# Two levels of a blockwise score computation: one product per head instead of two, with the keys stored even blocks first

## Chip, cores and metric

The kernel runs on one core of one Trainium2 chip. The time is device microseconds of one execution, as the median of three. All times below that have a place in the run are microseconds from the start of the profiled span.

## What is computed

The program is a decoder of three layers on 256 tokens of width 1024. The first two layers (`first_block`) mix retention and stick-breaking attention and are not touched by the change. The last one (`second_block`) has an HGRN2 mixer with 6 heads of 128 channels beside a small pooling mixer, then an MLP. The part that matters:

```python
def chunk_step(state, inp):            # chunks of 64 tokens
    qb, kb, vb, lfb = inp
    b = jnp.cumsum(lfb, axis=2)        # log forget gates, per channel
    diff = jnp.where(causal, b[:, :, :, None, :] - b[:, :, None, :, :], -jnp.inf)
    scores = jnp.einsum('bhtk,bhsk,bhtsk->bhts', qb, kb, jnp.exp(diff))
    o = (jnp.einsum('bhts,bhsv->bhtv', scores, vb)
         + jnp.einsum('bhtk,bhkv->bhtv', qb * jnp.exp(b), state))
```

Every score between a query t and an earlier key s carries, for each of 128 channels, the product of the forget gates between s and t.

## The kernel before

**Weights.** All weights come as pieces of 1 MB through a ring of four slots (`raw`). SP issues the load of a piece once the piece four before it has been used (`piece_used`). ScalarE rounds each piece to `w_hi` (`convert`, L888), VectorE computes `w_lo` (L1317), and TensorE makes the products with both. The second block's mixer has 17 pieces: f 0 to 2, q 3 to 5, pool 6, v 7 to 9, g 10 to 12, wout 13 to 16. The MLP after it has 32. All matmuls of the program are issued in `mm`, so they all have line L497 in the profile, and tiles tell them apart.

**Scores without a chunk loop.** The kernel does not carry a state. It builds the scores by levels, n = 0 to 6, with blocks of m = 1, 2, 4, ..., 64 rows (`LEVELS`). At level n, a query in an odd block of m rows meets the keys in the even block just ahead of it. After a level, the queries of the odd blocks are multiplied by the forget product of the block ahead (`next_query`, L1734, tile `qp`). The keys of the next level are made in a ring of three buffers (`k_ring`, reached as `k_level(n)`): VectorE multiplies the even blocks by the forget product of the odd block behind them (`next_keys`, L1699, semaphore `k_even`), ScalarE copies the odd blocks (`carry_keys`, L1117, semaphore `k_odd`). A last step, `cross`, joins the two tiles of 128 tokens from `k_cross` (L1696 and L1115).

**The products.** For a level, `pairs` issues 12 fp32 matmuls, one for each of 6 heads and 2 tiles of 128 tokens. The stationary operand is all 128 keys of the tile, even and odd blocks; the moving operand is the 64 queries of the odd blocks. A fp32 matmul appears in the profile as two weight loads and two matmul records. The results stand as 128 x 768 in two of the PSUM banks 4 to 7, alternating by level (`pair_bank`).

**Placing.** Only the blocks on the diagonal are wanted. `put` copies them to `st`: VectorE for levels 0 to 3 with a mask (L1751), ScalarE for levels 4 to 6 (L1132), as 4, 2 and 1 activations of m partitions each. After that `st` and `cross` are multiplied with the values (`slot` "out"), with `placed_act` as the semaphore.

**The order of the work** is written out by hand, by piece k. `PAIR_SLOTS` says where TensorE puts each level between the products of the weight pieces: slot 2k lies in the middle of piece k, slot 2k + 1 behind it. Level 4 is in slot 17, level 5 in slot 18 (middle of piece 9), level 6 in slot 20 (middle of piece 10), cross in slot 21, out in slot 22, the pooling product and the means in slot 23. ScalarE's and VectorE's orders are in the `if k == ...` lists of their blocks. Around the change they are, for ScalarE: `carry_keys(4)`, take piece 8 (L1070), `convert`, `carry_keys(5)`, `put(4)`, `carry_keys(6)`, `put(5)`, take piece 9, `convert`, `put(6)`, take piece 10, `convert`, `put(CROSS)`; for VectorE: `next_keys(4)`, `convert`, `next_query(4)`, `next_keys(5)`, `next_query(5)`, `next_keys(6)`, two pooling windows, `convert`, two windows (L1765), `next_query(6)` (L1730), `pool_means` (L1773, L1776), then the clamp of piece 10 (L1708).

Of the kernel before, what the change touches and what calls it, by code (L numbers as in the profile page):

```python
# [25 lines left out]
ALU = mybir.AluOpType  # L26
ACT = mybir.ActivationFunctionType
X_AXIS = mybir.AxisListType.X

P = 128  # L30
D = 1024
T = 256
TILES = T // P
# [3 lines left out]
RET_H, SB_H, HG_H = 4, 8, 6  # L37
CAUSAL = T + P
SB_SCALE = P ** -0.5
CHUNK = 64  # L40
LEVELS = (1, 2, 4, 8, 16, 32, 64)
# [72 lines left out]
def build(nc, x, w_in, p_ret, p_sb, w_out, w_up, w_down, g_mix, g_mlp, g_final, norm_mix_g_2, w_in_2, pool_w_2,  # L114
# [3 lines left out]
    with ctx:  # L118
# [7 lines left out]
        def place(name, shape, dtype, offset=None):  # L126
            size = int(np.prod(shape[1:])) * mybir.dt.size(dtype)
            if offset is None:
                offset = at[0]
                at[0] += -(-size // 32) * 32  # L130
            assert base + offset + size <= slab_base(nc, 0), name
            return nc.alloc_sbuf_tensor_at(name, shape, dtype, offset=base + offset)
# [30 lines left out]
        later, ones = sq_r[:, 2, :], sq_r[:, 3, :]  # L163
# [59 lines left out]
        k_cross = place("k_cross", [P, HG_H, P], F32)  # L223
# [3 lines left out]
        qp = place("qp", [P, HG_H, T], F32)  # L227
        spans = [hz] + [place(f"span{m}", [P, HG_H, T // m], F32) for m in LEVELS[1:]]
        hv = place("hv", [P, TILES, HG_H * P], F32)
        st = place("st", [P, HG_H * TILES, P], F32)  # L230
# [8 lines left out]
        def sem(name):  # L239
            return ctx.enter_context(nc.semaphore(name))  # L240
# [50 lines left out]
        q_ready, k_even, k_odd, pairs_full, placed_dve, placed_act = (  # L291
            sem(n) for n in ("q_ready", "k_even", "k_odd", "pairs_full", "placed_dve", "placed_act"))
# [15 lines left out]
        def mixer_piece(k):  # L308

            return MIXER[k]  # L310
# [52 lines left out]
        def k_level(n):  # L363

            return hk if n == 0 else k_ring[:, (n - 1) % K_RING]

        def blocks(tile, m, odd):

            return tile.rearrange("p h (b two m) -> p (h b) two m", two=2, m=m)[:, :, odd, :]

        def other(n, odd):

            m = LEVELS[n]
            b = spans[n][:, :, :].rearrange("p h (b two) -> p (h b) two", two=2)[:, :, odd:odd + 1]
            return b.to_broadcast([P, HG_H * T // (2 * m), m])
# [119 lines left out]
        def _(pe):  # L495
# [149 lines left out]
            for L in range(DEPTH):  # L645
# [63 lines left out]
                for k in range(MIX_PIECES):  # L709
                    kind, i = mixer_piece(k)  # L710
                    piece = Place(k, (L, LAYER_PIECES))
                    use = Place(mixer_use(k), (L, LAYER_USES))
                    if kind in ("sbv", "rv"):
# [28 lines left out]
                        elif k > 1:  # L742
                            for t in range(TILES):
                                products(0, t, 0)
                                last = products(0, t, 1)
# [47 lines left out]
            def pairs(kind, i):  # L793

                if kind == "diag":
                    pe.wait_ge(f_k, 2 * (i + 1))
                    pe.wait_ge(silu_done, i + 1)
                    for j in range(4):
                        h, t = 2 * i + j // 2, j % 2
                        c = slice(t * P, (t + 1) * P)  # L800
                        last = mm(ps[:, 4 + i, j * P:(j + 1) * P], hk[:, h, c], hq[:, h, c], True, True)
                elif kind == "level":
                    m = LEVELS[i]
                    o = ps[:, pair_bank(i):pair_bank(i) + 2, :].rearrange("p b c -> p (b c)")
                    if i <= MASKED + 1:
                        pe.wait_ge(placed_dve, i + 2)
                    else:
                        pe.wait_ge(placed_act, i - MASKED - 1)
                    pe.wait_ge(q_ready, DIAGS + i)
                    pe.wait_ge(k_even, i)  # L810
                    pe.wait_ge(k_odd, i)
                    for j in range(HG_H * TILES):
                        tokens = slice((j % 2) * P, (j % 2 + 1) * P)
                        rhs = qp[:, j // 2, tokens].rearrange("p (b two m) -> p b two m", two=2, m=m)[:, :, 1, :]
                        last = mm(o[:, j * CHUNK:(j + 1) * CHUNK].rearrange("p (b m) -> p b m", m=m),
                                  k_level(i)[:, j // 2, tokens], rhs, True, True)
                elif kind == "cross":
                    o = ps[:, pair_bank(CROSS):pair_bank(CROSS) + 2, :].rearrange("p b c -> p (b c)")
                    pe.wait_ge(placed_act, CROSS - MASKED - 1)
                    pe.wait_ge(q_ready, DIAGS + CROSS)  # L820
                    pe.wait_ge(k_even, CROSS)
                    pe.wait_ge(k_odd, CROSS)
                    for h in range(HG_H):
                        last = mm(o[:, h * P:(h + 1) * P], k_cross[:, h, :], qp[:, h, P:T], True, True)
                last.then_inc(pairs_full, 1)
# [28 lines left out]
            for k in range(MIX2_PIECES):  # L854
                kind, i = mixer2_piece(k)
                piece, use = Place(first + k), Place(use0 + k)
                if kind == "v":
                    hi, lo = split_ready(piece)
                    pe.wait_ge(pair_free, use.count(1))
                    for t in range(TILES):  # L860
                        if t == 1:
                            slot(2 * k)
                        for kk in range(KT):
                            w = slice(kk * 256, (kk + 1) * 256)
                            last = three(ps[:, 2 * use.slot(2) + t, 0:256], hT[:, kk, :], t, hi[:, w], lo[:, w],
                                         kk == 0, kk == KT - 1)
# [15 lines left out]
        def _(act):  # L882
# [61 lines left out]
            for L in range(DEPTH):  # L944
# [54 lines left out]
                for k in range(MIX_PIECES):  # L999
                    kind, i = mixer_piece(k)  # L1000
                    piece = Place(k, (L, LAYER_PIECES))
                    use = Place(mixer_use(k), (L, LAYER_USES))
                    if kind in ("sbv", "rv"):
                        if i % 2 == 1:

                            act.wait_ge(piece_used, piece.count(SLOTS + 1))
                            b = ps[:, 2 * use.slot(2), :]
# [10 lines left out]
                    if kind in ("rg", "ga", "gb") and gate_at(kind, i) or (kind, i) == ("psb", 0):  # L1018
# [5 lines left out]
                        o = z if g is None else gates[:, g[0], 2 * g[1]:2 * g[1] + 2, :]  # L1024
# [79 lines left out]
            def carry_keys(n):  # L1104

                if n == 0:
                    act.wait_ge(f_k, HG_H)
                else:
                    act.wait_ge(k_even, n)
                    act.wait_ge(k_odd, n)  # L1110
                if n >= K_RING and n < CROSS - 1:
                    act.wait_ge(pairs_full, DIAGS + n - K_RING + 2)
                m = LEVELS[n]
                if n == CROSS - 1:
                    act.activation(k_cross[:, :, m:P], k_level(n)[:, :, m:P], ACT.Copy).then_inc(k_odd, 1)  # L1115
                else:
                    act.activation(blocks(k_level(n + 1), m, 1), blocks(k_level(n), m, 1), ACT.Copy).then_inc(k_odd, 1)  # L1117

            def put(n):

                act.wait_ge(pairs_full, DIAGS + n + 1)
                o = ps[:, pair_bank(n):pair_bank(n) + 2, :].rearrange("p b c -> p (b c)")[:, 0:HG_H * P]
                if n == CROSS:
                    act.activation(cross[:, :, :], o.rearrange("p (h c) -> p h c", c=P), ACT.Copy).then_inc(placed_act, 1)
                    return
                if n == MASKED:
                    act.wait_ge(placed_dve, DIAGS + MASKED)
                m = LEVELS[n]
                o = o.rearrange("p (j c) -> p j c", c=CHUNK)
                for b in range(CHUNK // m):  # L1130
                    s = slice(2 * m * b, 2 * m * b + m)
                    last = act.activation(st[s, :, 2 * m * b + m:2 * m * (b + 1)], o[s, :, m * b:m * (b + 1)], ACT.Copy)  # L1132
                last.then_inc(placed_act, 1)
# [15 lines left out]
            for k in range(MIX2_PIECES):  # L1149
                kind, i = mixer2_piece(k)  # L1150
# [10 lines left out]
                if k == 11:  # L1161
                    for r in range(DIAGS):
                        act.wait_ge(o_full, r + 1)
                        o = ps[:, 4 + r, :].rearrange("p (h t) -> p h t", h=2)
# [146 lines left out]
        def _(dve):  # L1311
# [113 lines left out]
            for L in range(DEPTH):  # L1425
# [99 lines left out]
                for k in range(MIX_PIECES):  # L1525
                    kind, i = mixer_piece(k)
                    piece = Place(k, (L, LAYER_PIECES))
                    use = Place(mixer_use(k), (L, LAYER_USES))
                    if kind in ("sbv", "rv"):
                        if i % 2 == 1:  # L1530
# [5 lines left out]
                            else:  # L1536
                                b = ps[:, bank:bank + 2, :].rearrange("p t (h c) -> p t h c", h=2)
# [3 lines left out]
                                for t in range(TILES):  # L1541
                                    last = dve.scalar_tensor_tensor(
                                        out=retqkv[:, 2 * (i // 2):2 * (i // 2) + 2, 2 + t, :],
                                        in0=sums[:, t, :].unsqueeze(2).to_broadcast([P, 2, T]), scalar=-1.0 / T,
                                        in1=b[:, t], op0=ALU.mult, op1=ALU.add)
# [40 lines left out]
                    if kind in ("rg", "ga", "gb"):  # L1586

                        n = gate_at(kind, i)
# [94 lines left out]
            def next_keys(n):  # L1683

                if n == 0:
                    dve.wait_ge(f_k, HG_H)
                    dve.wait_ge(f_done, HG_H)
                else:
                    dve.wait_ge(span_done, n)
                    dve.wait_ge(k_even, n)  # L1690
                    dve.wait_ge(k_odd, n)
                if n >= K_RING and n < CROSS - 1:
                    dve.wait_ge(pairs_full, DIAGS + n - K_RING + 2)
                m = LEVELS[n]
                if n == CROSS - 1:
                    dve.tensor_tensor(k_cross[:, :, 0:m], k_level(n)[:, :, 0:m],  # L1696
                                      spans[n][:, :, 1:2].to_broadcast([P, HG_H, m]), ALU.mult).then_inc(k_even, 1)
                else:
                    dve.tensor_tensor(blocks(k_level(n + 1), m, 0), blocks(k_level(n), m, 0), other(n, 1),  # L1699
                                      ALU.mult).then_inc(k_even, 1)  # L1700
# [98 lines left out]
            for k in range(MIX2_PIECES):  # L1799
                kind, i = mixer2_piece(k)  # L1800
# [121 lines left out]
```

## Time and profile before

| | |
|---|---|
| median of 3 runs | 1245.2 us (1245.06 to 1245.97) |
| profiled execution | 1246.07 us, span 1244.3 us |
| granted TensorE clock, mean | 0.998 of full |
| TensorE busy | 1213.6 us (98%) |
| TensorE weight loads | 1062.6 us (85%) |
| VectorE busy | 890.3 us (72%) |
| ScalarE busy | 631.0 us (51%) |
| second block's mixer | about 932 to 1061 us |

The span is the time between the first and the last instruction in the profile; the time of an execution holds a little more (here 1.77 us). Weight loads are listed beside the matmuls because they overlap with them. Busy shares are means over the whole run and say little of one stage; for that the timeline and the chain of work that ended last are read.

### The profile page before, as it was taken

How to read it: one execution, taken by the hardware profiler on the slowest of the kernel's cores; microseconds unless marked ns; L12 is line 12 of the kernel's file. 1: busy time of each engine (PE TensorE's matmuls, PEld its weight loads, DVE VectorE, ACT ScalarE, POOL GpSimd, SP SyncE). 2: the span in 40 equal slices, each digit the busy share in tenths (PEclk: the TensorE clock that was granted, in tenths of full speed). 3: DMA queues.
4: the chain of work that ended last, by engine and by line, in shares of the span. 5: the costliest groups of instructions: out<-in, count | busy, mean ns of one | idle time of the engine just before them, and what ended most of it. 6: DMA issues, size and time to landing. Idle time of an engine off the chain costs nothing.

```text
span 1244.3 us, 17057 instructions
## 1 busy us (share of the span) xinstructions
PE 1213.6 (98%) x6810; PEld 1062.6 (85%) x6810; DVE 890.3 (72%) x1040; ACT 631.0 (51%) x823; POOL 56.3 (5%) x70
## 2 busy tenths in 40 slices
PE   5999999999999999999999999999989999999998
PEld 4888888888888887888888888888879998988886
DVE  5577798888666676777888777666677766766665
ACT  4454576635343344555677445434458457443442
POOL 1000120001000000000220001000010000100000
PEclk9999999999999999999999999999999999999999
DMA  6854545555655656655555555565646334655552
GB/s 233 272 158 147 169 147 159 179 192 171 201 186 186 202 169 216 193 146 163 164 150 164 200 172 194 178 200 189 200 167 195 102 102 136 202 181 192 202 181 107
DMA packets 163082, 219.85 MB, mean 177 GB/s; under 512 B 5712, under 2 KB 134224, under 8 KB 163024
## 3 DMA queue, kind: packets, MB, share of 16 engines
q1 hardware_dynamic: 163024, 219.04, 54.6%
q8 instruction: 41, 0.67, 0.2%
q14 instruction: 17, 0.14, 0.0%
HBM read 217.98 MB, written 1.05 MB: 176 GB/s over the span
## 4 chain that ended last, share of the span: by engine, by line
PE 70%; issue 18%; DVE 5%; ACT 4%; DMA 2%; POOL 1%; SPq 0%; POOLq 0%; DVEq 0%; ACTq 0%
PE ps L497 69%; DVE w_lo L1317 2%; ACT w_hi L888 1%; DMA raw<-in_w_in_dram 1%; DMA decay_c<-in_decay_dram 1%; PE ps L532 1%; POOL retqkv L1284 1%; ACT junk L902 0%; DMA gain<-in_g_mix_dram 0%; DVE xs L1363 0%; DVE retqkv L1494 0%; DVE hT L1323 0%; ACT hz L1086 0%; ACT htmp L1094 0%; DVE htok L1347 0%
## 5 line engine op out<-in xcount | busy, mean ns | idle before, releaser
L1317 DVE TENSOR_TENSOR w_lo<-raw,w_hi 128x1024 fp32r<-128x1024 f32 x402 | 486.3, 1253 | 93.3 <-ACT w_hi L888 93.2
L888 ACT ACTIVATE w_hi<-raw 128x1024 fp32r<-128x1024 f32 x402 | 402.3, 1052 | 187.0 <-DMA raw<-in_w_up_dram 120.6
L497 PE MATMUL ps<-hT,w_hi 128*128 128x512 f32 (+1 forms) x1952 | 426.3, 365 | 6.8 <-DVE gr L1329 3.5
L497 PEld LDWEIGHTS ps<-hT,w_hi 128*128 128x128 f32 x1952 | 339.7, 190 | 62.2 <-issue 4.7
L497 PE MATMUL ps<-w_hi,uT 128*128 128x512 f32 x768 | 244.0, 390 | 0.0
L497 PE MATMUL ps<-hT,w_lo 128*128 128x256 f32 x1696 | 239.8, 283 | 0.0
L497 PEld LDWEIGHTS ps<-hT,w_lo 128*128 128x128 f32 x1696 | 225.4, 192 | 7.0
L894 ACT ACTIVATE carry<-ps 128x512 f32<-128x512 f32 x114 | 67.9, 596 | 261.8 <-PE ps L497 261.7
L497 PEld LDWEIGHTS ps<-w_hi,uT 128*128 128x128 f32 x768 | 144.4, 188 | 29.7 <-DVE uT L1323 0.6
L497 PE MATMUL ps<-w_lo,uT 128*128 128x512 f32 x384 | 149.9, 390 | 0.0
L497 PE MATMUL ps<-w_hi,hT 128*128 128x512 f32 (+1 forms) x480 | 142.3, 374 | 5.9 <-DVE w_lo L1317 4.5
L1395 DVE TENSOR_TENSOR us<-ps,carry 128x512 f32<-128x512 f32 x48 | 33.2, 691 | 108.4 <-ACT carry L894 108.4
L497 PEld LDWEIGHTS ps<-w_hi,hT 128*128 128x128 f32 x480 | 88.1, 190 | 21.8 <-issue 6.9
L497 PE MATMUL ps<-w_lo,hT 128*128 128x512 f32 (+1 forms) x240 | 88.9, 370 | 0.0
L497 PEld LDWEIGHTS ps<-w_lo,uT 128*128 128x128 f32 x384 | 72.3, 188 | 13.3
L497 PEld LDWEIGHTS ps<-w_lo,hT 128*128 128x128 f32 x240 | 45.7, 191 | 7.1
L1399 DVE SCALAR_TENSOR_TENSOR usq<-us 128x512 f32<-128x512 f32 x48 | 33.2, 692 | 1.6
L1323 DVE TENSOR_TENSOR uT<-usq,uT 128x512 fp32r<-128x512 f32 x48 | 33.2, 692 | 1.6
L908 ACT ACTIVATE hT<-ps 128x512 fp32r<-128x512 f32 x24 | 13.8, 595 | 38.2 <-PE ps L532 38.2
L497 PE MATMUL ps<-sbT,w_hi 128*128 128x512 f32 x128 | 30.9, 394 | 0.0
L497 PE MATMUL ps<-retT,w_hi 128*128 128x512 f32 x128 | 30.5, 391 | 0.0
L497 PEld LDWEIGHTS ps<-sbT,w_hi 128*128 128x128 f32 x128 | 23.7, 188 | 4.7
(194 smaller groups left out, 920.2 us busy)
## 6 DMA issues: line engine op xcount, KB each, us to landing
raw<-in_w_in_dram SPq DMA_DIRECT2D x77, 1024.0 KB, 5.7
raw<-in_w_up_dram SPq DMA_DIRECT2D x48, 1024.0 KB, 5.3
raw<-in_w_down_dram SPq DMA_DIRECT2D x48, 1024.0 KB, 4.9
raw<-in_w_out_dram SPq DMA_DIRECT2D x12, 1024.0 KB, 4.9
raw<-in_p_sb_dram SPq DMA_DIRECT2D x8, 1024.0 KB, 5.2
raw<-in_p_ret_dram SPq DMA_DIRECT2D x8, 1024.0 KB, 5.0
xs<-in_x_dram SPq DMA_DIRECT2D x2, 512.0 KB, 6.4
gain<-in_g_mix_dram SPq DMA_DIRECT2D x2, 512.0 KB, 6.9
```

The costliest lines, as they stand in the source:

```text
L497: return pe.matmul(o, lhsT, rhs, start=start, stop=stop)
L532: last = pe.transpose(ps[:, token_bank(t, c), k * P:(k + 1) * P], htok[:, t, c * HALF + k * P:c * HALF + (k + 1) * P], ident)
L888: act.activation(w_hi[:, s, half], raw[:, s, half], ACT.Copy).then_inc(hi_ready, 1)
L894: act.activation(carry[:, use.slot(2), :, :], ps[:, b:b + 2, T:2 * T], ACT.Copy).then_inc(pair_act, 1)
L908: act.activation(hT[:, 4 * c:4 * c + 4, t * P:(t + 1) * P], ps[:, token_bank(t, c), :].rearrange("p (k c) -> p k c", c=P), ACT.Copy).then_ ...
L1284: pool.tensor_tensor(v, v, rope_c[:, 0:1, :].to_broadcast([P, RET_H, T]), ALU.mult).then_inc(rope_cos, 1)
L1317: last = dve.tensor_tensor(w_lo[:, s, half], raw[:, s, half], w_hi[:, s, half].bitcast(F32), ALU.subtract)
L1323: return dve.tensor_tensor(o, value, hi.bitcast(F32), ALU.subtract)
L1395: dve.tensor_tensor(us[:, :, :], ps[:, b:b + 2, 0:T], carry[:, use.slot(2), :, :], ALU.add).then_inc(pair_free, 1)
L1399: dve.scalar_tensor_tensor(out=usq[:, :, :], in0=us[:, :, :], scalar=0.0, in1=us[:, :, :], op0=ALU.max, op1=ALU.mult).then_inc(u_squared, 1)
```

## The change

Level 5 (m = 32) and level 6 (m = 64) are stored and multiplied in another way (`APART = 5`).

- Their key buffers hold first the even blocks of all heads and both tiles, then the odd blocks: each half is 6 x 128 columns.
- TensorE issues 6 matmuls for the level instead of 12: one for each head, with the head's 128 even-block keys of both tiles as the stationary operand and its 128 odd-block queries of both tiles as the moving one.
- `next_keys(4)` and `next_keys(5)` remain one VectorE operation each, with patterns of three free dimensions. `carry_keys(4)` and `carry_keys(5)` become two activations each, of half the columns. `carry_keys(6)` and `next_keys(6)` read the same blocks from their new place.
- `put(5)` becomes 4 activations of 32 partitions x 6 heads x 32 columns (was 2 of 32 x 12 x 32), `put(6)` 2 of 64 x 6 x 64 (was 1 of 64 x 12 x 64). Source and target start at different partitions in part of them.

```diff
+        APART = 5
+        def apart(n, later):
+            return k_level(n).rearrange("p h t -> p (h t)").rearrange("p (two hb) -> p two hb", two=2)[:, later]
+        def keys_from(n, odd):
+            m = LEVELS[n]
+            if n < APART:
+                return k_level(n).rearrange("p h (b two x m) -> p two (h b) x m", two=2, x=2, m=m)[:, :, :, odd, :]
+            return apart(n, odd).rearrange("p (hb two m) -> p two hb m", two=2, m=m)
+        def keys_to(n, odd):
+            m = LEVELS[n]
+            v = k_level(n + 1).rearrange("p h t -> p (h t)")
+            return v.rearrange("p (two hb x m) -> p two hb x m", two=2, x=2, m=m)[:, :, :, odd, :]
+        def other_apart(n):
+            m = LEVELS[n]
+            b = spans[n][:, :, :].rearrange("p h (b s two) -> p s (h b) two", s=2, two=2)[:, :, :, 1:2]
+            return b.to_broadcast([P, 2, HG_H * T // (4 * m), m])
...
                     pe.wait_ge(k_odd, i)
-                    for j in range(HG_H * TILES):
+                    for h in range(HG_H if i >= APART else 0):
+                        queries = qp[:, h, :].rearrange("p (b two m) -> p b two m", two=2, m=m)[:, :, 1, :]
+                        last = mm(o[:, h * P:(h + 1) * P].rearrange("p (b m) -> p b m", m=m),
+                                  apart(i, 0)[:, h * P:(h + 1) * P], queries, True, True)
+                    for j in range(HG_H * TILES if i < APART else 0):
...
                 if n == CROSS - 1:
-                    act.activation(k_cross[:, :, m:P], k_level(n)[:, :, m:P], ACT.Copy).then_inc(k_odd, 1)
+                    odd = apart(n, 1).rearrange("p (h b m) -> p h b m", h=HG_H, m=m)[:, :, 0, :]
+                    act.activation(k_cross[:, :, m:P], odd, ACT.Copy).then_inc(k_odd, 1)
+                elif n >= APART - 1:
+                    for s in range(2):
+                        last = act.activation(keys_to(n, 1)[:, s], keys_from(n, 1)[:, s], ACT.Copy)
+                    last.then_inc(k_odd, 1)
...
+                if n >= APART:
+                    o = o.rearrange("p (h c) -> p h c", c=P)
+                    tiles = st[:, :, :].rearrange("p (h t) c -> p h t c", t=TILES)
+                    for b in range(T // (2 * m)):
+                        t, at_row = b // (CHUNK // m), 2 * m * (b % (CHUNK // m))
+                        last = act.activation(tiles[at_row:at_row + m, :, t, at_row + m:at_row + 2 * m],
+                                              o[b * m:(b + 1) * m, :, b * m:(b + 1) * m], ACT.Copy)
+                    last.then_inc(placed_act, 1)
+                    return
...
                 if n == CROSS - 1:
-                    dve.tensor_tensor(k_cross[:, :, 0:m], k_level(n)[:, :, 0:m],
+                    even = apart(n, 0).rearrange("p (h b m) -> p h b m", h=HG_H, m=m)[:, :, 0, :]
+                    dve.tensor_tensor(k_cross[:, :, 0:m], even,
                                       spans[n][:, :, 1:2].to_broadcast([P, HG_H, m]), ALU.mult).then_inc(k_even, 1)
+                elif n >= APART - 1:
+                    dve.tensor_tensor(keys_to(n, 0), keys_from(n, 0), other_apart(n), ALU.mult).then_inc(k_even, 1)
```

## Rows read from the trace of the kernel before

**Rows 1.** The page, part 1: busy time, share, instructions.

```profile
PE 1213.6 (98%) x6810; PEld 1062.6 (85%) x6810; DVE 890.3 (72%) x1040; ACT 631.0 (51%) x823; POOL 56.3 (5%) x70
```

**Rows 2.** Chain that ended last, 970 to 1245: start, length, what.

```profile
974.49 53.13 PE ps L497 x456
...
1063.43 173.28 PE ps L497 x906
```

**Rows 3.** Timeline of weight loads around levels 5 and 6: start, length, instruction.

```profile
1002.24 2.77 PEld L497 LDWEIGHTS ps<-qp,k_ring 128*128 128x128 f32 x24
1004.93 0.19 PEld L497 LDWEIGHTS ps<-w_hi,hT 128*128 128x128 f32 x1
...
1010.67 2.77 PEld L497 LDWEIGHTS ps<-qp,k_ring 128*128 128x128 f32 x24
```

**Rows 4.** Timeline of weight loads around cross and at the start of out.

```profile
1016.23 1.43 PEld L497 LDWEIGHTS ps<-qp,k_cross 128*128 128x128 f32 x12
1017.57 0.30 PEld L497 LDWEIGHTS ps<-hT,w_hi 128*128 128x128 f32 x2
...
1020.44 0.30 PEld L497 LDWEIGHTS ps<-st,hv 128*128 128x128 f32 x2
```

**Rows 5.** Timeline of TensorE's matmuls, 1002 to 1029.

```profile
1002.36 2.79 PE L497 MATMUL ps<-qp,k_ring 128*128 128x64 f32 x24
...
1016.34 1.50 PE L497 MATMUL ps<-qp,k_cross 128*128 128x128 f32 x12
...
1027.45 1.03 PE L497 MATMUL ps<-pmix,pool_w 128*128 128x256 f32 x4
1028.31 2.74 PE L497 MATMUL ps<-o_square,sq_c 128*128 128x512 f32 x6
```

**Rows 6.** Timeline of ScalarE, 999 to 1028; in brackets the idle time before.

```profile
999.40 0.84 ACT L1117 ACTIVATE k_ring<-k_ring 128x768 f32<-128x768 f32 x1
1000.13 1.31 ACT L1132 ACTIVATE st<-ps 16x192 f32<-16x192 f32 x4
...
1005.18 0.98 ACT L1132 ACTIVATE st<-ps 32x384 f32<-32x384 f32 x2 [1.94 <-PE ps L497]
1008.11 0.60 ACT L1070 ACTIVATE hv<-ps 128x512 f32<-128x512 f32 x1 [1.95 <-PE ps L497]
...
1013.62 0.81 ACT L1132 ACTIVATE st<-ps 64x768 f32<-64x768 f32 x1 [3.02 <-PE ps L497]
1016.54 0.60 ACT L1070 ACTIVATE hg<-ps 128x512 f32<-128x512 f32 x1 [2.12 <-PE ps L497]
...
1018.93 0.80 ACT L1124 ACTIVATE cross<-ps 128x768 f32<-128x768 f32 x1
...
1027.65 0.60 ACT L1070 ACTIVATE hg<-ps 128x512 f32<-128x512 f32 x1 [2.28 <-PE ps L497]
```

**Rows 7.** Timeline of VectorE, 998 to 1018.

```profile
998.58 2.36 DVE L1317 TENSOR_TENSOR w_lo<-raw,w_hi 128x1024 fp32r<-128x1024 f32 x2 [1.80 <-ACT w_hi L888]
1000.86 0.95 DVE L1734 TENSOR_TENSOR qp<-qp,span 128x768 f32<-128x768 f32 x1
...
1009.68 2.36 DVE L1317 TENSOR_TENSOR w_lo<-raw,w_hi 128x1024 fp32r<-128x1024 f32 x2 [1.75 <-ACT w_hi L888]
1011.96 0.88 DVE L1765 TENSOR_TENSOR pads<-pads 128x256 f32<-128x256 f32 x2
1013.62 0.56 DVE L1730 TENSOR_TENSOR qp<-qp,span 128x384 f32<-128x384 f32 x1 [0.78 <-PE ps L497]
1017.29 0.43 DVE L1708 TENSOR_SCALAR htmp<-hg 128x512 f32<-128x512 f32 x1 [0.71 <-ACT hg L1070]
```

**Rows 8.** By line: ns min/median/max, first and last start.

```profile
L1699 DVE TENSOR_TENSOR k_ring<-k_ring,span x5: 944/954/960, 960.8 to 1001.7; 128x768 f32<-128x768 f32 x5
...
L1751 DVE COPY_PREDICATED st<-levels_c,ps x4: 983/1444/1906, 978.5 to 995.0; 128x768 f32<-128x768 uint32 x4
```

**Rows 9.** The page, part 6: KB each, median us from issue to landing.

```profile
raw<-in_w_out_dram SPq DMA_DIRECT2D x12, 1024.0 KB, 4.9
```

## The prediction

> **What bounds the kernel.** I read the page's busy shares first. TensorE is busy 98% of the span [rows 1], so time can only be won where TensorE itself gets shorter or where one of its rare gaps closes. Then the chain that ended last, around the change: from 974.49 it is TensorE alone for 53.13 us and 456 instructions [rows 2]. Levels 5 and 6, cross and out all lie in that stretch. Near 1027.6 the chain passes to ScalarE's take of piece 11, before which ScalarE had stood idle 2.28 us for TensorE [rows 6]; so that take follows TensorE's time. From 1063.43 it is TensorE alone again for 173.28 us, to the end of the MLP [rows 2]. What TensorE saves at levels 5 and 6 should thus reach the end, unless another engine now comes late.
>
> **What the change removes.** The third view is the timeline of weight loads, whose start times give the pace. Level 5 runs from 1002.24 to the next product's load at 1004.93: 2.69 us for 24 instructions (12 fp32 matmuls of two each), or 0.112 us an instruction. Level 6, from 1010.67, shows the same 24 loads with the same 2.77 us of records, so I take 2.69 for it too [rows 3]. Their moving operand has 64 columns [rows 5]. Cross has 128 columns and 12 instructions, and runs from 1016.23 to 1017.57 [rows 4, 5]: 1.34 us, again 0.112 us each. So between 64 and 128 columns the width costs nothing. Wider ones do cost: the four instructions of the pooling product, with 256 columns, take 0.86 us (1027.45 to 1028.31), or 0.215 each [rows 5]. Halved, that is 0.107 for 128 columns, just what the weight load's pace of 0.112 hides. At 64 columns half of the time is the loading of 128 keys for too little work.
>
> After the change each of the two levels is 6 matmuls, 12 instructions, with 128 loaded keys and 128 moving columns: the form of cross. Its price is that of cross, 1.34 us. The saving is 2.69 - 1.34 = 1.35 us a level, 2.70 us in both.
>
> One thing differs from cross: the moving queries stand in runs of 32 or 64 with gaps of the same size, while cross reads 128 in a row. No row has such a read at 128 fp32 columns. The bounds: at best 0.112, since the loads keep their pace; at worst 0.215, the row of 256 columns, as if the gaps were streamed too. That would be 2.58 us a level, a saving of 0.11 each or 0.22 in both. I take 0.112, because the same strided read at 64 columns shows nothing beyond it.
>
> The page "TensorE: Matmul & The Clock Gate" of the Trainium skill, section "LDWEIGHTS (loading the stationary operand)", puts a weight load at its columns divided by 1.2, so 107 ns for 128 columns; the rows have 112, near to it. By the page the sum would be an estimated 24 x 0.107 = 2.57 us instead of 2.70.
>
> **What it adds on ScalarE.** An activation of 384 elements per partition takes 0.49 (two of them 0.98), one of 768 takes 0.81 to 0.84, one of 192 takes 0.33 (four of them 1.31) [rows 6].
> - `carry_keys(4)` and `(5)`: 2 x 0.49 for 0.84, so 0.14 more each. The second delays `put(4)` (1.31 us from 1000.13) to about 1000.3 to 1001.6; level 6 is the first to need it, at 1009.3.
> - `put(5)`: 4 x 0.33 for 0.98, 0.33 more. It starts after level 5, now near 1003.85, and ends near 1005.2; ScalarE's next work, the take of piece 9, comes at 1008.11 - 1.35 = 1006.8. 1.6 us are left.
> - `put(6)`: 2 x 0.49 for 0.81, 0.17 more. It starts near 1010.95 and ends near 1011.9; the take of piece 10 comes at 1016.54 - 2.70 = 1013.8. 1.9 us are left.
>
> The shifted partitions and smaller patterns have no row at these sizes. Nothing below these prices is likely; above, even twice the price (2.6 us for `put(5)`, 2.0 for `put(6)`) ends before the take or at it. Behind `put(6)` wait the take and rounding of pieces, then `put(CROSS)`, for which out waits: that ends at 1019.73 before, and out loads at 1020.44 [rows 4, 6], a margin of 0.71 us that moves with both. So I cost ScalarE at nothing.
>
> **What it adds on VectorE.** `next_keys(4)` and `(5)` are again one operation of 768 elements, before 0.94 to 0.96 us. A pattern of short runs can cost VectorE up to double: the masked placing goes from 0.98 to 1.91 [rows 8]. Here the runs are 16 and 32 long, so I take 0.95; twice it is the upper bound. Behind `next_keys(4)`, VectorE waits 1.80 us for the rounding of a weight piece, which covers 0.95 more [rows 7]. Behind `next_keys(5)` comes `next_query(5)`, which needs level 5: free at 1002.7 (1001.7 [rows 8] and 0.95) against 1003.85, so 1.15 us of cover. Nothing again.
>
> **What the earlier TensorE meets.** Level 5 needs its queries from VectorE at 1000.86 + 0.95 = 1001.81 [rows 7] and starts at 1002.24 as before, since nothing ahead of it moves. Level 6 would start at 1009.3; its keys were done at 1002.7, its queries will be near 1004.8. Cross would start at 1013.5 and needs `next_query(6)`. VectorE's conversion at 1009.68 moves by 1.35 to 1008.3, the windows end at 1011.5, so the query runs 1011.5 to 1012.1. That is 0.6 us behind level 6, yet 1.4 ahead of cross. `pool_means` ends near 1014.5, when the clamp of piece 10 (1017.29 - 2.70 = 1014.6) is due [rows 7]: just in time. The takes of pieces 9, 10 and 11 all waited for TensorE (1.95, 2.12 and 2.28 us) [rows 6] and move with it. The weight piece for the rounding behind the take of piece 10 is asked for when piece 9 is used, at 1006.5 now, and lands 4.9 us later [rows 9], at 1011.4, needed at 1014.3. SP has nothing else queued there, and POOL no part in it. The number of DMAs does not change.
>
> **Sum.** 1.35 + 1.35 + 0 + 0 = 2.70 us. The profiled span becomes 1244.3 - 2.7 = 1241.6, its execution 1246.07 - 2.7 = 1243.4. The profiled execution was 0.87 above the median of 1245.2, so the median becomes 1242.5, which is 0.217% less. A measurement of this kernel can tell about 0.2%, or 2.49 us, from no change; the forecast lies only just beyond.
>
> **Rivals.**
> A. The forecast, 1242.5 us. For it: cross and levels 5 and 6 side by side at one pace.
> B. Part of the gain turns into a wait or a slower read. The strided read at 128 columns costs, say, 0.16 an instruction, midway: 1.92 us a level, saving 0.77 each or 1.5 in all: 1243.7 us. Or cross or out meets a placement that comes as much too late. Against it: every margin above is 0.7 us or more.
> C. The columns decide: 6 x 128 is as many as 12 x 64, and nothing is saved but the 0.22 us of the bound: 1245.0 us. Against it: cross at 0.112. The page named above says in "Step-by-step: what each phase is for" that throughput is "purely `N cycles`", with N the moving columns; by that the change would give nothing, and the rows speak against it for widths this small.
> D. Slower: the placing of `put(6)` from half the partitions to the other half runs far beyond its row. It starts at 1010.95; 2.9 us to the take and 0.7 of out's margin are free, then each us costs one, and the 2.70 saved must be used up as well. It decides from 6.3 us for two activations, 3.15 each against 0.49. At 4.4 each the kernel would take 1247.7 us. Against it: nothing of 384 elements comes near.
>
> **Chances.** A 0.78, B 0.12, C 0.07, D 0.03. Within A, the medians scatter by some 0.3 us around a gain only 0.2 above the bound of 2.49, so I give 0.72 of it to faster by over 0.2% and the rest to within. Faster: 0.78 x 0.72 = 0.56. Within 0.2%: 0.22 + B + C = 0.41. Slower: D, 0.03. The range goes from 1241.7 (A with 0.3 of scatter and a gap of 0.5 us at a later wait closed) to 1244.2 (B with its scatter); it leaves out C and D.
>
> **What would show it.** In the profile after: 12 loads for each of the two levels, from their first load to the next product's 1.34 us; ScalarE's L1070 for piece 11 at 1024.95 with an idle time of about 2.2 before it; `put(5)` near 1.3 and `put(6)` near 1.0 us; TensorE gapless from the first diagonal to the means. I would be wrong if the levels take over 1.6 us, if a gap stands ahead of cross or out, or if the span from the take of piece 11 to the end is not as long as before.

## The result and the profile after

In 20 executions each, the changed kernel took 1244.01 us (median; 1242.05 to 1248.13) and the kernel before 1247.08 us (1245.06 to 1248.8). The ratio is 0.9977, with a 95% interval of 0.9970 to 0.9984: 0.23% faster, where 0.217% was forecast. The forecast time, 1242.5 us, is 1.5 us too low. The measured median stands 0.2 us inside the upper end of the forecast range; worked out as 0.9977 of 1247.08 it is 1244.2, that end itself. The gain was right; the level from which it was taken away was not.

The profiled execution of the changed kernel took 1248.13 us, span 1246.4 us. That is longer than the profiled one of before, and the two spans must not be subtracted. First the weight loads of TensorE at the changed levels and at cross and out (start, length, instruction), which answer to [rows 3, 4]:

```profile
1006.76 1.43 PEld L522 LDWEIGHTS ps<-qp,k_ring 128*128 128x128 f32 x12
1008.11 0.19 PEld L522 LDWEIGHTS ps<-w_hi,hT 128*128 128x128 f32 x1
...
1013.85 1.43 PEld L522 LDWEIGHTS ps<-qp,k_ring 128*128 128x128 f32 x12
1015.20 0.30 PEld L522 LDWEIGHTS ps<-hT,w_hi 128*128 128x128 f32 x2
...
1018.07 1.43 PEld L522 LDWEIGHTS ps<-qp,k_cross 128*128 128x128 f32 x12
1019.41 0.30 PEld L522 LDWEIGHTS ps<-hT,w_hi 128*128 128x128 f32 x2
...
1022.28 0.30 PEld L522 LDWEIGHTS ps<-st,hv 128*128 128x128 f32 x2
```

Level 5 goes from 1006.76 to 1008.11 and level 6 from 1013.85 to 1015.20: 1.35 us each for 12 instructions, against 2.69. The gaps in the read of the queries cost nothing, as cross shows beside them. Then ScalarE and VectorE of the changed kernel around it, with the idle time before in brackets, which answer to [rows 6, 7]:

```profile
1003.92 0.93 ACT L1148 ACTIVATE k_ring<-k_ring 128x384 f32<-128x384 f32 x2
1004.75 1.31 ACT L1175 ACTIVATE st<-ps 16x192 f32<-16x192 f32 x4
...
1008.41 1.32 ACT L1168 ACTIVATE st<-ps 32x192 f32<-32x192 f32 x4 [0.66 <-PE ps L522]
1011.29 0.60 ACT L1099 ACTIVATE hv<-ps 128x512 f32<-128x512 f32 x1 [1.55 <-PE ps L522]
...
1015.51 0.99 ACT L1168 ACTIVATE st<-ps 64x384 f32<-64x384 f32 x2 [1.73 <-PE ps L522]
1018.38 0.60 ACT L1099 ACTIVATE hg<-ps 128x512 f32<-128x512 f32 x1 [1.89 <-PE ps L522]
...
1020.77 0.80 ACT L1158 ACTIVATE cross<-ps 128x768 f32<-128x768 f32 x1
...
1029.49 0.60 ACT L1099 ACTIVATE hg<-ps 128x512 f32<-128x512 f32 x1 [2.28 <-PE ps L522]
```

```profile
1015.14 0.88 DVE L1811 TENSOR_TENSOR pads<-pads 128x256 f32<-128x256 f32 x2
1015.94 0.55 DVE L1776 TENSOR_TENSOR qp<-qp,span 128x384 f32<-128x384 f32 x1
...
1019.13 0.43 DVE L1754 TENSOR_SCALAR htmp<-hg 128x512 f32<-128x512 f32 x1 [0.23 <-ACT hg L1099]
```

ScalarE still waits for TensorE before both placements and before all three takes, and `put(CROSS)` ends 0.71 us before out loads, as before. VectorE's `next_query(6)` (L1776) now comes from a busy engine at 1015.94, 0.7 after level 6, and still ends 1.6 before cross. `next_keys(4)` and `(5)` took 933 and 950 ns, no more than their 944 to 960 of before [rows 8].

**A measure that the scatter of these traces doesn't reach.** Runs of one kernel differ by more than this change gives. So I take, in each trace, the time from the first weight load of level 0 to the start of the chain's long TensorE part in the MLP. Before it is 1063.43 - 974.49 = 88.94 us [rows 2]. After, level 0 loads at 979.01 and that part starts here (chain that ended last: start, length, what):

```profile
966.25 63.21 PE ps L522 x528
...
1065.29 173.50 PE ps L522 x906
```

1065.29 - 979.01 = 86.28, so 2.66 us less, where 2.70 was forecast. All traces of the study by this measure:

| kernel | stretch, us | ratio to before (95%) | span of that trace, us |
|---|---|---|---|
| before | 88.94 | | 1244.3 |
| before_again | 88.97 | 1.0 (0.9991 to 1.0009) | 1245.1 |
| levels_twice | 88.98 | 0.9994 (0.9981 to 1.0007) | 1244.4 |
| placing_x5_in_turn | 87.92 | 0.9984 (0.9975 to 0.9993) | 1245.5 |
| only_level6 | 87.65 | 0.9998 (0.9988 to 1.0009) | 1244.1 |
| after | 86.28 | 0.9977 (0.9970 to 0.9984) | 1246.4 |
| after_again | 86.31 | 0.9987 (0.9975 to 0.9999) | 1241.8 |
| narrow_loads | 85.68 | 0.9981 (0.9970 to 0.9993) | 1242.7 |
| halves_old_layout | 82.88 | 0.9953 (0.9938 to 0.9969) | 1239.0 |
| halves_everywhere | 82.09 | 0.9935 (0.9922 to 0.9949) | 1238.6 |
| halves_everywhere_2 | 81.51 | 0.9938 (0.9925 to 0.9952) | 1236.3 |

The last column is the whole span of the profiled run, and scatters. Both `before` and `after` have two traces, and each pair agrees within 0.03 us in the stretch. The two of the best version differ by 0.6; experiment 6 shows why. The granted clock was 1.00 over the whole stretch in all eleven traces; a fall within it would show in this measure too.

### The profile page after: what moved, and what is told of

Same layout as the page of the kernel before. It is cut to its first block, busy times and chain, and to the rows that moved or that the text cites. A ratio compares the mean times of both kernels' runs of the same rounds, so it can differ in the third digit from the quotient of the medians.

```text
span 1246.4 us, 17014 instructions
## 1 busy us (share of the span) xinstructions
PE 1213.2 (97%) x6786; PEld 1061.2 (85%) x6786; DVE 890.2 (71%) x1040; ACT 631.4 (51%) x828; POOL 56.4 (5%) x70
## 3 DMA queue, kind: packets, MB, share of 16 engines
HBM read 217.98 MB, written 1.05 MB: 176 GB/s over the span
## 4 chain that ended last, share of the span: by engine, by line
PE 70%; issue 18%; DVE 4%; ACT 4%; DMA 3%; POOL 1%; SPq 0%; POOLq 0%; DVEq 0%; ACTq 0%
PE ps L522 69%; DVE w_lo L1360 2%; ACT w_hi L917 1%; DMA raw<-in_w_in_dram 1%; DMA decay_c<-in_decay_dram 1%; PE ps L557 1%; POOL retqkv L1327 1%; DMA raw<-in_w_down_dram 0%; DMA gain<-in_g_mix_dram 0%; DVE xs L1406 0%; DVE retqkv L1537 0%; ACT junk L931 0%; ACT hz L1115 0%; POOL meansq L1336 0%; DVE ry L1534 0%
```

## The experiments

**1. One level alone** (`only_level6`).

```diff
-        APART = 5
+        APART = 6
```

> The change on level 6 alone; level 5 keeps 12 products of 64 columns. Theory (the pace of the weight loads decides, 0.112 us an instruction, and TensorE's saving reaches the end whole): level 5 takes 2.69 us, level 6 takes 1.34 us, and the kernel is 1.35 us faster than before (0.1%), half of what both levels give. Rival (the gain measured for the change comes from elsewhere, such as a load that lands earlier or later at a layer's start): level 6 1.34 us all the same, but the time moves by something unlike 1.35 us, such as nothing or all of the 2.8 us.

Measured: 1246.45 us, ratio 0.9998 (0.9988 to 1.0009). The interval just reaches the 0.9989 of the theory, but by times alone nothing is shown. The trace decides:

```profile
1003.03 2.77 PEld L522 LDWEIGHTS ps<-qp,k_ring 128*128 128x128 f32 x24
1005.72 0.19 PEld L522 LDWEIGHTS ps<-w_hi,hT 128*128 128x128 f32 x1
...
1011.46 1.43 PEld L522 LDWEIGHTS ps<-qp,k_ring 128*128 128x128 f32 x12
1012.81 0.30 PEld L522 LDWEIGHTS ps<-hT,w_hi 128*128 128x128 f32 x2
```

Level 5 has 2.69 us, level 6 has 1.35, and the stretch is 87.65: 1.29 of 1.35 us arrive, about half of the whole change.

**2. TensorE's time given back** (`levels_twice`).

```diff
                         last = mm(o[:, h * P:(h + 1) * P]...,
                                   apart(i, 0)[:, h * P:(h + 1) * P], queries, True, True)
+                        last = mm(o[:, h * P:(h + 1) * P]...,
+                                  apart(i, 0)[:, h * P:(h + 1) * P], queries, True, True)
```

> As after, with every product of levels 5 and 6 issued twice (same result). It gives TensorE back 12 instructions a level, 2 x 1.34 = 2.7 us, and changes nothing else. Theory (TensorE's time at these levels passes to the end one for one): the time is that of before within 0.1%, 2.7 us above after. Rival (part of the gain is due to the other engines' new operations or to the layout): clearly below before.

Measured: 1247.09 us against 1246.85 of before, ratio 0.9994 (0.9981 to 1.0007); the stretch is 88.98, that of before within 0.04. The new operations of the other engines and the layout thus give nothing by themselves; the gain is all TensorE's 24 instructions fewer. That they cost nothing either is shown by `after`, where 2.66 of the 2.70 us arrive.

**3. ScalarE's margin** (`placing_x5_in_turn`).

```diff
+                        for again in range(5 if n == CROSS - 1 else 1):
+                            if again:
+                                act.wait_ge(spare, 4 * b + again)
                             last = act.activation(tiles[...], o[...], ACT.Copy)
+                            if n == CROSS - 1 and again < 4:
+                                last.then_inc(spare, 1)
```

> As after, with ScalarE's two placements of level 6 done five times over, one after the other through a semaphore (same result): 8 more activations of some 0.5 us, 4 us or a little more of work. By my margins (1.9 us to the take of the next piece, 0.7 us more until the out products wait) out starts about 1.3 to 2.3 us late and the time is that much above after. If ScalarE's work here were fully hidden: the time of after. If it passed through whole: 4 us above after.

Measured: 1246.24 us, ratio 0.9984 (0.9975 to 0.9993). In its trace (placements of level 6 and the take behind them; cross's placement; out):

```profile
1012.77 5.14 ACT L1172 ACTIVATE st<-ps 64x384 f32<-64x384 f32 x10 [1.73 <-PE ps L523]
1017.93 0.60 ACT L1100 ACTIVATE hg<-ps 128x512 f32<-128x512 f32 x1
...
1020.33 0.80 ACT L1159 ACTIVATE cross<-ps 128x768 f32<-128x768 f32 x1
...
1021.17 0.30 PEld L523 LDWEIGHTS ps<-st,hv 128*128 128x128 f32 x2 [1.57 <-ACT cross L1159]
```

The placements take 5.14 us instead of 0.99. TensorE waits 1.57 us for `cross` ahead of out, and the stretch is 1.61 us longer than in `after_again`. So 2.5 of the 4.15 us were hidden, against 2.6 of the forecast's margins: rival D's mechanism exists, in the place named, but it needs five times the work to give back 1.6 us.

**4. Narrow loads** (`narrow_loads`).

```diff
-                        last = mm(o[:, h * P:(h + 1) * P]...,
-                                  apart(i, 0)[:, h * P:(h + 1) * P], queries, True, True)
+                        for t in range(TILES):
+                            c = slice(h * P + t * CHUNK, h * P + (t + 1) * CHUNK)
+                            nb = CHUNK // m
+                            last = mm(o[t * CHUNK:(t + 1) * CHUNK, c]...,
+                                      apart(i, 0)[:, c], queries[:, t * nb:(t + 1) * nb, :], True, True)
```

> As after, but levels 5 and 6 again issue 12 products each: the 64 even-block keys of one tile as the stationary operand, 64 queries as the moving one; the results land on the same rows and columns as after. If a weight load costs by its columns, 64 columns take half of 0.112 us, the level's 24 instructions take about 1.34 us and the time is that of after. If each load costs 0.112 us whatever its width, the level takes 2.69 us and the time is that of before, 2.7 us above after. If products to different quarters of the partitions overlap, a level falls below 1.34 us and the kernel beats after by up to 1.3 us.

Measured: 1245.0 us, ratio 0.9981 (0.9970 to 0.9993), not told apart from after by the times. The trace shows the third case:

```profile
1003.59 0.19 PEld L522 LDWEIGHTS ps<-w_hi,hT 128*128 128x128 f32 x1
1003.91 0.78 PEld L522 LDWEIGHTS ps<-qp,k_ring 128*64 128x64 f32 x24
1004.76 0.19 PEld L522 LDWEIGHTS ps<-w_hi,hT 128*128 128x128 f32 x1
...
1010.70 0.78 PEld L522 LDWEIGHTS ps<-qp,k_ring 128*64 128x64 f32 x24
1011.55 0.30 PEld L522 LDWEIGHTS ps<-hT,w_hi 128*128 128x128 f32 x2
```

24 instructions take 0.85 us up to the next wide load, 0.035 each, less than a third of 0.112. Their own pace is faster still: the last of the 24 starts at 1004.55, so there are 0.64 us from the first start to the last, 0.028 each, a quarter of 0.112. They start in pairs, one load for each half of the result's rows, and a pair comes every 0.058 us. The other 0.21 us lie between the last narrow load and the next wide one (1004.76). On the way in there are 0.32 us between the last wide load (1003.59) and the first narrow one (1003.91), where such loads otherwise follow after 0.12. The change of form costs 0.20 us there, beside the 0.21 that the 0.85 already hold. A level thus costs 1.05 instead of 1.34, and the stretch is 85.68, 0.6 us below after. The Trainium skill's page "TensorEngine Tiling (Array Packing)", section "Tiling Modes", says under "Key Properties" that changing the mode drains the engine; the gap agrees.

**5. Halves in the old layout** (`halves_old_layout`): the kernel before, with only the products cut.

```diff
-                        last = mm(o[:, j * CHUNK:(j + 1) * CHUNK]..., k_level(i)[:, j // 2, tokens], rhs, True, True)
+                        if m == 64:
+                            last = mm(o[0:64, j * CHUNK:(j + 1) * CHUNK]..., k_level(i)[:, j // 2, tokens][:, 0:64], rhs, ...)
+                            continue
+                        for g in range(2):
+                            half = P // (2 * m) // 2
+                            c = slice(j * CHUNK + g * 32, j * CHUNK + (g + 1) * 32)
+                            last = mm(o[g * 64:(g + 1) * 64, c]..., k_level(i)[:, j // 2, tokens][:, g * 64:(g + 1) * 64],
+                                      rhs[:, g * half:(g + 1) * half, :], True, True)
```

> The kernel before, keys in their old order, all placements as before; only the products are cut: levels 0 to 5 into halves of 64 keys and 32 queries on rows 0 to 63 and 64 to 127 in turn, level 6 with 64 keys and 64 queries, always on rows 0 to 63. Levels 0 to 5 give 1.0 us each as above. Level 6 tells whether the pace of 0.035 comes from the turn between two halves of the rows: if so, level 6 stays at the load's 0.056 an instruction, 1.34 us in all; if the width alone decides, it takes 0.85 us. In all 7.3 to 7.8 us below before if TensorE is the bound, 3 to 6 if VectorE is.

Measured: 1240.82 us, ratio 0.9953 (0.9938 to 0.9969). Levels 5 and 6 in its trace:

```profile
999.01 1.51 PEld L497 LDWEIGHTS ps<-qp,k_ring 128*64 128x64 f32 x48 [0.53 <-issue]
1000.56 0.19 PEld L497 LDWEIGHTS ps<-w_hi,hT 128*128 128x128 f32 x1
...
1006.51 1.47 PEld L497 LDWEIGHTS ps<-qp,k_ring 128*64 128x64 f32 x24
1008.05 0.30 PEld L497 LDWEIGHTS ps<-hT,w_hi 128*128 128x128 f32 x2
```

Level 5, whose halves take turns between rows 0 to 63 and 64 to 127, runs 48 instructions in 1.55 us, 0.032 each. Level 6, always on rows 0 to 63, needs 1.54 us for 24, 0.064 each. Both hold the way back to wide loads, as in experiment 4; from start to start within the level, level 6's loads come every 0.058 us. So width alone brings the pace from 0.112 to 0.058, and the turn between two halves of the rows halves it again, to the 0.028 of `narrow_loads`, which has 64 moving columns too.

The stretch is 82.88, 6.1 us below before, where at least 7.3 was expected. The levels themselves save 6 x 1.14 + 1.15 = 8.0 us. Six changes of form take 1.2 of it (the one ahead of level 0 lies before the stretch). Levels 3 and 5, ahead of which the loads stand still for 0.53 us, start 4.98 us after the level before them instead of 4.59, which takes 0.8 more.

**6. Halves everywhere** (`halves_everywhere`, twice): experiment 4, and besides it levels 0 to 4 cut as in experiment 5, and the diagonals:

```diff
-                        last = mm(ps[:, 4 + i, j * P:(j + 1) * P], hk[:, h, c], hq[:, h, c], True, True)
+                        for g in range(2):
+                            part = slice(g * 64, (g + 1) * 64)
+                            last = mm(ps[part, 4 + i, j * P + g * 64:j * P + (g + 1) * 64],
+                                      hk[:, h, c][:, part], hq[:, h, c][:, part], True, True)
```

> Levels 5 and 6 as in narrow_loads; besides, each product of levels 0 to 4 is split into two of 64 loaded keys and 32 moving queries, and each diagonal product into two of 64 and 64, each half on its own 64 rows of the result (the unwanted blocks are not computed). In narrow_loads such instructions ran at 0.035 us each. Theory (that pace holds for them all and TensorE is the bound of the stretch): levels 0 to 4 take 48 x 0.035 = 1.7 us instead of 2.69, the diagonals the same, so 6 x 1.0 = 5.9 us less than narrow_loads and 9.6 us less than before. Rival (VectorE's queries, keys and placings, which follow each other level by level, become the bound): TensorE waits ahead of the levels, and 3 to 6 us against before are left. Second rival (32 moving columns run no faster than 0.056): nothing over narrow_loads.

> The best version again, to narrow its interval: 0.9935 last time. TensorE's stretch from the first product of level 0 to the take of piece 11 should be shorter than before by what the pieces sum to (level 0 to 4: 5 x 1.17, levels 5 and 6: 2 x 1.84, the last diagonal group: 0.4, less some 1.2 us of waits for VectorE's queries): about 8.7 us, 0.7%. If the earlier result was a favourable draw, it comes out nearer to 0.996.

Measured: 1240.43 us, ratio 0.9935 (0.9922 to 0.9949); again 1238.63 us, ratio 0.9938 (0.9925 to 0.9952). That is the fastest version: 0.6% below before, and its interval lies clear of that of after. The chain that ended last, of the first of the two:

```profile
963.31 16.84 PE ps L522 x192
980.15 0.49 issue
980.64 9.24 PE ps L522 x144
989.88 0.35 issue
990.24 9.24 PE ps L522 x144
999.48 0.35 issue
999.83 21.91 PE ps L522 x216
```

Before, this stretch was TensorE without a gap [rows 2]; now it has three, of 0.49, 0.35 and 0.35 us, ahead of levels 1, 3 and 5. The stretch is 82.09 and 81.51, so 6.9 and 7.4 us shorter: neither the 9.6 first expected, nor the 8.7 of the second sum, nor as little as the rival's 3 to 6. The levels save 5 x 1.14 + 2 x 1.84 = 9.4 us. Six changes of form at 0.2 us, in neither sum, take 1.2 of it, and the three waits take 1.3 in the first trace; that leaves 6.9. The 0.4 us of the last diagonal group, in the second sum, lie ahead of the stretch. The second trace has two waits in the stretch (0.75 us), as TensorE there waits for VectorE ahead of level 0 and not ahead of level 1; that leaves 7.4, and it is the difference between the two traces.

The trace calls the gaps "issue", but the times show what they are for. Level 3 of the first trace (VectorE's query product for it, then TensorE's loads):

```profile
989.19 0.95 DVE L1790 TENSOR_TENSOR qp<-qp,span 128x768 f32<-128x768 f32 x1
...
990.21 1.51 PEld L522 LDWEIGHTS ps<-qp,k_ring 128*64 128x64 f32 x48 [0.53 <-issue]
```

The queries are ready at 990.14 and the loads start 0.07 us later. The same 0.07 stands at all seven such waits: three and two in the traces of this version and two in `halves_old_layout`. Ahead of this query product VectorE makes a `w_lo`, for which it had itself waited 1.85 us for ScalarE. Another order was not tried.

The old-layout halves alone give 6.1 of the 6.9 to 7.4, so the layout of the change adds about 1 us once the products are cut.

**7. The scatter** (`after_again`, `before_again`).

> The changed kernel once more, on the chip of the three below. The mechanism: levels 5 and 6 at 1.34 us each in the trace; 2.7 us (0.22%) faster than before. My forecast took the medians to scatter by 0.3 us; if the scatter comes instead from where the first loads of a layer land and from short stretches at the lower clock, this trace shows other such waits than the last one, and the distance between two traces of the same kernel is made up of them alone.

> The kernel before, once more, for the scatter. Levels 5 and 6 at 2.69 us each. My forecast rested on three runs within 0.9 us and took the median to move by 0.3 us between measurements. Theory now: runs of one kernel differ by 2 to 5 us, through the landing of the first weight pieces of a layer (5.4 to 7.9 us in the traces so far, at about 458 and 938) and stretches at the lower clock of about 1.6 us each; this trace differs from the first one of the same kernel in those places alone, and the medians of this one and of its companion differ by up to 1 us. Rival (the first three runs were on a faster chip and runs on one chip agree within 0.3 us): no such scatter within this measurement.

Measured: after again 1245.11 us, ratio 0.9987 (0.9975 to 0.9999), a fainter gain than the 0.9977 of the first measurement; the two intervals overlap. The kernel before against itself gives 1.0, but its single runs went from 1244.8 to 1248.99, and those beside them from 1245.15 to 1253.19. Its medians were 1245.2 (three runs), 1247.08, 1246.85, 1247.23, 1246.63 and 1246.87. The last four were taken on three chips (the last two on one), so a difference between chips doesn't explain the scatter: on each of the three, single runs lie over 4 us apart.

Where does it go? The chains of two traces of the same changed kernel, spans 1246.4 and 1241.8. First the one shown above:

```profile
612.22 128.01 PE ps L522 x704
749.42 152.70 PE ps L522 x808
902.14 5.43 DMA raw<-in_w_down_dram
939.84 7.87 DMA raw<-in_w_in_dram
```

Then `after_again`:

```profile
612.60 126.42 PE ps L522 x704
748.21 167.88 PE ps L522 x882
937.00 6.75 DMA raw<-in_w_in_dram
974.30 50.45 PE ps L522 x432
```

The same 704 instructions take 128.01 and 126.42: 1.59 us. The granted clock of the first trace is 0.79 between 612 and 620 (columns: window, its length, TensorE busy with instructions, granted clock, DMA share, GB/s), and in the second 1.00:

```profile
604.00:612.00 8.00, 6.46 (x37) 1.00 0.47 144
612.00:620.00 8.00, 7.78 (x35) 0.79 0.40 120
966.00:970.00 4.00, 3.75 (x23) 0.69 0.00 0
970.00:974.00 4.00, 4.00 (x32) 0.89 0.22 55
```

```profile
612.00:620.00 8.00, 7.40 (x41) 1.00 0.49 143
```

Both had waited 1.8 us shortly before, yet only the first fell to the lower of the two levels (1.2 of 2.4 GHz) for part of those 8 us. From -0.38 us at 612 the first trace is 1.21 behind at the MLP of the second layer, 2.84 when the first weights of the second block are asked for (on the way TensorE had to wait for a `w_down` piece, 5.43 us in its chain, which the other's chain doesn't have there), 3.96 when they land (7.87 against 6.75), 4.71 at level 0 (the clock again, 966 to 974), and 4.68 at the MLP. Of 4.6 us nothing arises where the change is. Ahead of the fall at 966 the first trace had waited 3.27 us for its weight loads and the second only 1.54, yet `placing_x5_in_turn` waited 3.06 us there and kept 1.00. Why the clock falls in one run and not in another after such waits stays open.

The two traces of before differ elsewhere again. `before_again` is 1.30 us behind already where TensorE's first long part starts (23.50 against 22.20), a place that its expectation didn't name; by the end 0.8 are left. In all eleven traces that part starts between 21.56 and 23.50, the load near 458 takes 5.26 to 6.18 us, and the one near 938 takes 5.73 to 7.87.

## Why the prediction was right, and where not

- **TensorE bounds the stretch:** right. `levels_twice` returns to 88.98 us, and what the levels save arrives, but for the changes of form and VectorE's late queries in the versions with cut products.
- **1.34 us for 12 instructions of 128 columns:** right (1.35). The lower bound of the strided read, 0.112 an instruction, holds; 0.215 is out. Rival C, the columns decide, is out, and so is B's slower read.
- **2.70 us in all:** 2.66 and 2.63 in the traces of after. The last 0.04 to 0.07 us have no line of their own. The ratio, 0.9977, was forecast as 0.9978.
- **ScalarE's additions cost nothing:** right; 0.93, 1.32 and 0.99 us were forecast as 0.98, 1.3 and 1.0. The margin of 2.6 us ahead of out measured 2.5. So neither the late placement of rival B nor rival D came about.
- **VectorE's additions cost nothing:** right; the bound of twice the time wasn't touched. The clamp after `pool_means` had 0.23 us to spare where I saw it just in time.
- **The level of the time: wrong, and this step failed.** I took 1245.2 us, the median of three runs, for the kernel's time, moved the profiled span's gain onto it, and wrote that "the medians scatter by some 0.3 us". That term was 1.9 us too small. With 11 to 29 runs the median of before was 1246.6 to 1247.2 in all five measurements, and single runs span almost 4 us and more. Medians of that many runs do lie close together, those of before at least (the two of after are 1.1 apart); the median of three that I used did not. The twenty runs beside the changed kernel begin with the same three times, and two of them are the two lowest of the twenty: a lucky draw for the kernel, and not its time. Put on 1247.08, the same saving of 2.70 gives 1244.4, near the measured 1244.01. The range, 1241.7 to 1244.2, was built from uncertainty in the gain almost alone: its upper end is rival B's 1243.7 and 0.5 us more. Yet waits in which the traces turned out to differ stood in the chain of before: loads of 5.47 us at 458 and 6.09 us at 938, where a layer's first weights land with nothing to cover them. How much of the scatter of all runs comes from them, from the start of the program and from the clock isn't shown; the traces are single runs.
- **The chances:** 0.56 to faster by over 0.2% came out, with the interval on both sides of the bound, and `after_again` falls short of it.

## What to carry to other kernels

Price fp32 products of up to 128 moving columns by the pace of their weight loads, start to start, not by their columns: fewer loads of full width, or narrow ones taking turns between two halves of the result's rows. Narrow ones pay for the way there and back, so they need to come in numbers; and the engine that feeds them must be early enough. Where a gain of 0.2% is forecast, the level needs its own error. Three runs don't give it; take more, or read which transfers and clock stretches stand uncovered in the chain, and widen the range by their spread. To judge such a change, compare a stretch between two fixed points of the traces; here it agreed within 0.03 us where the medians of before, with that of the three runs, wandered by 2.

## What the runs showed of the hardware

- fp32 products with 128 loaded columns have one pace from 64 to 128 moving columns, 0.112 us an instruction. With 64 loaded columns and 64 moving ones it is 0.058 from start to start on the same rows (`halves_old_layout`, level 6). When successive products write rows 0 to 63 and 64 to 127 in turn it is 0.028 to 0.029, with 64 moving columns (`narrow_loads`) or 32 (`halves_old_layout`, level 5) alike.
- Going over from 128 loaded columns to 64 leaves 0.32 us between two loads instead of 0.12; going back leaves 0.21 (`narrow_loads`).
- ScalarE's copies from PSUM rows to other rows (32 x 192 at 0.33, 64 x 384 at 0.49 us) cost what unshifted ones of as many elements do (16 x 192 at 0.33, 32 x 384 at 0.49).
- One kernel, 11 to 29 runs at a time: 1244.7 to 1253.2 us, with mean granted clocks of 0.995 to 0.999. On one chip alone it was 1244.8 to 1253.2.
